# Modulation chunks of the second block: four pairs with four buffers instead of eight pairs with two

## What was changed

The 16 chunks go beside the first four pairs, four to a pair, into four buffers: the two of before, the first 2048 columns of `acc` and columns 2048 to 4095 of `tmp`. The zero tile of the first PSUM matmuls moves from `tmp` to the output buffer, which is cleared anyway. SyncE's loop over the pairs is unrolled, and VectorE's loop is split after four pairs. The loads of the last four pairs carry no chunks.

```diff
--- before.py
+++ after.py
@@ -890,7 +890,8 @@
                     if k == 0:
                         for j in (3, 4):
                             pool.wait_ge(sem(f"ada2_used{j}"), len([i for i in range(ADA2_AHEAD) if i % 5 == j]))
-                        pool.memset(acc[:, 2 * D:6 * D], 0.0)
+                        for j in range(2):
+                            pool.memset(acc[:, (2 + 2 * j) * D:(4 + 2 * j) * D], 0.0).then_inc(sem(f"ada2_side_used{2 + j}"), 1)
 
                 @block.tensor
                 def _(pe):
@@ -1314,7 +1315,7 @@
             oh = tmp[:, 1024:1280].rearrange("p (t n) -> p t n", t=NT)
             ohw = tmp[:, 1280:1536].rearrange("p (t n) -> p t n", t=NT)
             pT = tmp[:, 1536:1792]
-            zero = tmp[:, 1792:1792 + 512]
+            zero = outb[:, 0:512]
             y_ps, gate_ps, up_ps, out_ps = ps[0:4], ps[4], ps[5], ps[6:8]
             n = f"{k}"
 
@@ -1348,7 +1349,7 @@
 
             def load_spared(sp, pair, it, par):
 
-                if not isinstance(it, int):
+                if not isinstance(it, int) or it > 1:
                     sp.wait_ge(sem("gate_used" + n), it - 1)
                 for e in SPARE:
                     load_weights(sp, e, 0, pair, par)
@@ -1370,16 +1371,12 @@
                         sides(sp, 0)
 
                     load_spared(sp, 1, 1, 1)
-                    with sp.Fori(1, NP // 2) as i:
-                        for par in (1, 0):
-                            it = 2 * i - par
-                            load_spared(sp, it + 1, it + 1, 1 - par)
-                            load_rest(sp, it, it, par)
-                            if sides is not None:
-                                sides(sp, it)
+                    for it in range(1, NP - 1):
+                        load_spared(sp, it + 1, it + 1, (it + 1) % 2)
+                        load_rest(sp, it, it, it % 2)
+                        if sides is not None and it < ADA2_PAIRS:
+                            sides(sp, it)
                     load_rest(sp, NP - 1, NP - 1, 1)
-                    if sides is not None:
-                        sides(sp, NP - 1)
                     rounds = sp.value_load(rounds_i[0:1, 0:1], min_val=1, max_val=ROUNDS)
                     with sp.If(rounds > 1):
                         with sp.Fori(1, rounds) as q:
@@ -1432,7 +1429,7 @@
                                 last.then_inc(sem("y_done" + n), 1)
 
 
-                    pe.wait_ge(sem("moe_zero" + n), 1)
+                    pe.wait_ge(sem("out0_done" + n), 1)
                     for b in range(4):
                         pe.matmul(y_ps[b][:, :], zero[:, 0:P], zero, start=True, stop=False, skip_group_check=True)
                     pe.wait_ge(sem("oh_done" + n), 1)
@@ -1531,21 +1528,18 @@
                         v.wait_ge(sem("down_used" + n), it + 1)
                         v.tensor_copy(outb[:, 0:512], out_ps[0][:, :]).then_inc(sem("out0_done" + n), 1)
 
-                    v.memset(zero, 0.0).then_inc(sem("moe_zero" + n), 1)
+                    v.memset(outb[:, 0:512], 0.0).then_inc(sem("out0_done" + n), 1)
                     slots_of(0)
                     v.memset(pT, 0.0).then_inc(sem("pT_done" + n), 1)
-                    v.memset(outb[:, 0:512], 0.0).then_inc(sem("out0_done" + n), 1)
                     v.memset(outb[:, 512:1024], 0.0).then_inc(sem("out1_done" + n), 1)
                     if sides is None:
                         with v.Fori(0, rounds * NP) as it:
                             body(it, None)
                     else:
-                        with v.Fori(0, NP) as it:
+                        with v.Fori(0, ADA2_PAIRS) as it:
                             body(it, sides)
-                        with v.If(rounds > 1):
-                            with v.Fori(NP, rounds * NP) as it:
-                                body(it, None)
-                        v.nop()
+                        with v.Fori(ADA2_PAIRS, rounds * NP) as it:
+                            body(it, None)
 
                     def y_of(g):
                         return tmp[:, 2304 + g * 512:2304 + (g + 1) * 512] if g < 3 else tmp[:, 0:512]
@@ -1562,21 +1556,26 @@
                             xs = x3[:, t, h * 512:(h + 1) * 512]
                             v.tensor_tensor(xs, xs, y_of(g - 1), ALU.add).then_inc(sem("x_new" + n), 1)
 
+        ADA2_PAIRS = 4
+        ADA2_SIDE = [side[:, 0:2 * D], side[:, 2 * D:4 * D], acc[:, 0:2 * D], tmp[:, 2 * D:4 * D]]
+
         def ada2_side(eng, it):
 
-            for j in range(2):
-                ws = ada2_slot(j)
-                before_ = len([i for i in range(ADA2_AHEAD) if i % 5 == j])
-                cols = slice((2 + 2 * j) * D, (4 + 2 * j) * D)
-                if eng is nc.sync:
-                    eng.wait_ge(sem(f"ada2_used{j}"), it + before_)
-                    eng.dma_start(ws, inp["ada_w_2"][0][bass.ds(it * P, P), cols]).then_inc(sem(f"ada2_loaded{j}"), 16)
-                else:
-                    a = acc[:, cols]
-                    eng.wait_ge(sem(f"ada2_loaded{j}"), 16 * it + 16 * (before_ + 1))
-                    eng.wait_ge(sem(f"ada2_used{j}"), it + before_)
-                    eng.scalar_tensor_tensor(a, ws, cond[:, bass.ds(it + KC, 1)], a, ALU.mult, ALU.add).then_inc(
-                        sem(f"ada2_used{j}"), 1)
+            for r in range(2):
+                for j in range(2):
+                    n_, ws = 2 * r + j, ADA2_SIDE[2 * r + j]
+                    cols = slice((2 + 2 * j) * D, (4 + 2 * j) * D)
+                    if eng is nc.sync:
+                        if it:
+                            eng.wait_ge(sem(f"ada2_side_used{n_}"), it + r)
+                        eng.dma_start(ws, inp["ada_w_2"][0][(2 * it + r) * P:(2 * it + r + 1) * P, cols]).then_inc(
+                            sem(f"ada2_side_loaded{n_}"), 16)
+                    else:
+                        a = acc[:, cols]
+                        eng.wait_ge(sem(f"ada2_side_loaded{n_}"), 16 * it + 16)
+                        eng.wait_ge(sem(f"ada2_side_used{j if r else 2 + j}"), it + 1)
+                        eng.scalar_tensor_tensor(a, ws, cond[:, bass.ds(2 * it + (KC + r), 1)], a, ALU.mult, ALU.add).then_inc(
+                            sem(f"ada2_side_used{n_}"), 1)
 
         route(0, 16, True)
         if until > 4:
```

## The program it belongs to

```python
cond = silu(c_2)                       # 1024 values
mod  = cond @ ada_w_2 + ada_b_2        # ada_w_2: 1024 x 6144, columns in six vectors of 1024
sh1, sc1, gt1, sh2, sc2, gt2 = split(mod, 6)   # used by the second block only

# first block's experts: top 2 of 16, D = 1024, hidden size 512
hid = silu(einsum('td,edf->tef', t, w_gate)) * einsum('td,edf->tef', t, w_up)
y   = einsum('tef,efd->td', hid * gates, w_down)
```

## The kernel as it stood

| | before |
|---|---|
| median of 3 runs | 1484.38 us (1478.32 to 1486.15) |
| the profiled execution's own time | 1484.08 us |
| its span in the profile | 1482.3 us |
| TensorE busy (matmul) | 1160.5 us, 78% |
| VectorE busy | 529.3 us, 36% |
| ScalarE busy | 260.9 us, 18% |
| memory read | 403.92 MB, 273 GB/s over the span |
| transfer rate in slices 9 to 13 of 40 (37 us each) | 428, 426, 427, 430, 427 GB/s |

### One profiled run, no edit

One profiled execution on the slowest core, in us unless ns is written; L12 is line 12 of the kernel. 1 busy time (PEld: TensorE's weight loads), 2 busy tenths in 40 slices (PEclk: granted clock), 3 DMA queues, 4 the chain that ended last, 5 costly groups with the idle time before them and its releaser, 6 DMA issues. The chain is left out here.

```text
span 1482.3 us, 17064 instructions
## 1 busy us (share of the span) xinstructions
PE 1160.5 (78%) x6643; PEld 688.1 (46%) x6643; DVE 529.3 (36%) x1312; ACT 260.9 (18%) x654; POOL 41.6 (3%) x100
## 2 busy tenths in 40 slices
PE   2799688998899979788999997867666576566656
PEld 2688536443343347466777776543221221222212
DVE  5369573232233320665744446233011011010111
ACT  1233202111111220323522220011100100101000
POOL 0000000000000020000011100000000000000000
PEclk9999795999999979888999997878887887878888
DMA  9667954799999773022101101753999999999995
GB/s 346 233 253 263 413 191 183 296 428 426 427 430 427 298 270 118 17 98 74 57 2 57 58 16 44 281 234 139 421 422 422 422 422 422 422 422 422 422 421 232
DMA packets 78635, 405.72 MB, mean 274 GB/s; under 512 B 14231, under 2 KB 15444, under 8 KB 45812
## 3 DMA queue, kind: packets, MB, share of 16 engines
q1 hardware_dynamic: 78580, 404.98, 67.9%
HBM read 403.92 MB, written 1.05 MB: 273 GB/s over the span
## 5 line engine op out<-in xcount | busy, mean ns | idle before, releaser
L1049 PE MATMUL ps<-ring,hT_sb 128*32 128x512 f32 x768 | 117.0, 766 | 72.4 <-DMA ring<-in_expert_w_gate 42.1
L1412 PE MATMUL ps<-ring,hT_sb 128*64 128x512 f32 x448 | 117.6, 609 | 7.3 <-DMA ring<-in_expert_w_gate 5.5
L1049 PEld LDWEIGHTS ps<-ring,hT_sb 128*32 128x32 f32 x768 | 28.7, 136 | 154.4 <-issue 91.8
L1049 PE MATMUL ps<-side,hT_sb 128*32 128x512 f32 x256 | 42.6, 826 | 36.3 <-DMA side<-in_expert_w_up 18.5
L529 PE MATMUL ps<-hT_sb,ring 128*128 128x256 f32 x256 | 63.2, 398 | 7.7 <-ACT hT_sb L335 7.7
L1412 PEld LDWEIGHTS ps<-ring,hT_sb 128*64 128x64 f32 x448 | 36.4, 140 | 60.1 <-issue 52.9
L1061 PE MATMUL ps<-ring,tmp 128*32 128x512 f32 x384 | 49.6, 662 | 18.4 <-DMA ring<-in_expert_w_down 18.4
L1115 ACT ACTIVATE hT_sb<-ps,modc 128x128 f32<-128x128 f32 x72 | 27.1, 457 | 190.6 <-PE ps L1032 190.6
L1153 DVE TENSOR_TENSOR tmp<-ps,tmp 128x512 f32<-128x512 f32 x8 | 5.5, 692 | 153.4 <-ACT tmp L1123 153.4
L529 PEld LDWEIGHTS ps<-hT_sb,ring 128*128 128x128 f32 x256 | 48.8, 198 | 18.7 <-DVE hT_sb L328 7.7
L1622 PE MATMUL ps<-hT_sb,ring 128*128 128x256 f32 (+1 forms) x240 | 56.3, 392 | 1.4 <-DVE gate_rows L1801 1.4
(11 more groups left out here) (495 smaller groups left out, 1888.3 us busy)
## 6 DMA issues: line engine op xcount, KB each, us to landing
ring<-in_expert_w_gate SPq DMA_DIRECT2D x12, 4096.0 KB, 34.5
ring<-in_expert_w_up SPq DMA_DIRECT2D x12, 4096.0 KB, 34.7
ring<-in_expert_w_down SPq DMA_DIRECT2D x12, 4096.0 KB, 34.1
side<-in_ada_w SPq DMA_DIRECT2D x42, 1024.0 KB, 13.8
ring<-in_expert_w_down SPq DMA_DIRECT2D x16, 2048.0 KB, 17.5
ring<-in_expert_w_up SPq DMA_DIRECT2D x16, 2048.0 KB, 19.8
ring<-in_expert_w_gate SPq DMA_DIRECT2D x12, 2048.0 KB, 20.9
ring<-in_w_in SPq DMA_DIRECT2D x9, 2048.0 KB, 8.9
```

What stands on the lines that cost most here:

```text
L1049: last = pe.matmul(bank[es, :], xg[:, c, es], w[:, e, c % 4, :], start=(c == 0), stop=(c == KC - 1))
L1412: last = pe.matmul(bank[e * SLOTS:(e + 1) * SLOTS, :], xg[:, c, e * SLOTS:(e + 1) * SLOTS], dst(e, j, par)[:, c, :], start=(c == 0), stop= ...
```

## Timing with the edit

Run time went up by 0.58%.

The changed kernel takes 1493.42 us (median of 20 runs, 1484.46 to 1498.09) against 1484.41 us (1476.62 to 1487.30): ratio 1.0058, 95% interval 1.0041 to 1.0076, 6 to 11 us slower. The forecast was no change, 1485.5 us.

What follows compares the result with a forecast made beforehand. The prediction took the expert stage as bound by its transfers from about the third pair on. TensorE 0.5 us late at pair 7 plus 1 us for the clock, about +1.5 us, gave 1485.5 us, range 1478 to 1492.

Steps and rivals of the forecast that it cites:

- what bounds the stage: Expert stage: bound by its transfers from about the third pair to the last, the rate standing at 423 GB/s from 295 us.
- when pair 7's gate lands: Pair 7's gate matrix lands where it did, near 484 us: 4.9 us more transfers ahead of it, 4.9 us given back.
- the idle time at the start: Start of the stage, 255 to 265 us: queue at 64 GB/s, room for 3.6 MB; two more chunks there give back 4.9 us.
- pairs 4 to 7 need 29.5 us of transfers each: Pairs 4 to 7: 29.5 us of transfers and 29.6 us of TensorE each, so TensorE reaches pair 7 about 0.5 us late.
- the two paces: Per pair in pairs 4 to 7: transfers 29.5 us for six matrices, TensorE 29.6 us from gate to gate.
- the clock: After waits of about 10 us at pairs 3 and 4, TensorE may resume at a lower clock: 1 us added.
- VectorE: VectorE's 9.2 us per pair for four chunks, 4.62 us for two, fit between the hidden copy and the next scatter.
- the tail: Last two chunks after the last down matrix: free, since transfers end near 508 us and TensorE is busy to 515.
- The stated way to a slower end: Clock drop after pair 4's wait lasts and first extra chunks miss the early idle time: 4.9 plus about 4 us, 1493 us.

## Afterwards

### Why the forecast of no change was wrong

**The main cause.** The first expert stage became 7.9 us longer (256.9 to 264.8 us from the first gate matmul to the last scatter), because all 16 chunks now lie ahead of pair 4's gate matrices, where eight did before. TensorE waits 3.4, 7.5 and 6.4 us for those of pairs 2, 3 and 4, and is held last at pair 4, 142.2 us into the stage. From there it has four pairs of its own work at 29.9 us each, which no early transfer can shorten. Before, the last real wait was at pair 6, 196.0 us into the stage, with 60.9 us to go. The stage ends when the last held pair's gate has landed and the work behind it is done. In the table, times are in us from the first gate matmul; a pair is held when TensorE waits for its gate matrix:

| chunks beside pairs 0 to 7 | last held pair | its gate product starts | work behind it | stage |
|---|---|---|---|---|
| 2 2 2 2 2 2 2 2 (before) | 6 | 196.0 | 60.9 | 256.9 |
| 4 4 4 4 0 0 0 0 (the change) | 4 | 142.2 | 122.7 | 264.8 |
| 4 2 2 2 2 2 2 0 | 6 | 195.9 | 62.2 | 258.1 |
| 4 1 1 1 1 2 2 4 | 6 | 186.8 | 63.4 | 250.1 |
| 4 4 4 4 0 0 0 0, VectorE's work cut | 4 | 142.3 | 123.2 | 265.5 |
| 2 4 4 4 2 0 0 0 | 5 | 177.8 | 90.8 | 268.6 |

Each row adds up by its making; what the six kernels show is that both parts can be told ahead. The work behind pairs 6, 5 and 4 is 60.9, 90.8 and 120.8 us, 29.9 us a pair, plus up to 2.5 us where the last held gate product ran slow. The gate times follow from the bytes: a chunk is 2.46 us of transfers (1.05 MB at 427 GB/s), and two chunks more beside pair 0 are free. In the kernel before, the gate products of pairs 4, 5 and 6 start at 127.4, 161.7 and 196.0 us. The change puts eight chunks more ahead of pair 4's gate, two of them free: 127.4 + 6 x 2.46 = 142.1, measured 142.2. The same sum gives 196.0 for the deal that begins 4 2 2 (measured 195.9), 186.2 for 4 1 1 (186.8) and 176.5 for 2 4 4 (177.8).

**Right: what bounds the stage, and when pair 7's gate lands.** The forecast said that two chunks moved into the idle time at the start pay for two more ahead of pair 7, so that its gate matrix lands where it did. It landed 225.3 us into the stage instead of 225.5. With those two chunks taken out of the idle time (2, 4, 4, 4, 2, 0, 0, 0 chunks beside the eight pairs), the stage grew by another 3.8 us, against 4.9 us forecast for 2.1 MB at 427 GB/s.

**Wrong: that pairs 4 to 7 need 29.5 us of transfers each, so that TensorE reaches pair 7 only 0.5 us late.** This is the step that failed. The forecast never worked out when pair 4's gate lands and how much of TensorE's own work lies behind it; it took the two paces as equal. Each pair's loads include a gate matrix for the pair after next; behind pair 6 there is none, so from pair 4's gate to pair 7's gate the queue carries 12.6 + 12.6 + 10.5 MB and not three times 12.6. Pair 7's gate landed 476.1 - 393.0 = 83.1 us after pair 4's, where the forecast had 88.5. TensorE took 484.8 - 393.0 = 91.8 us for the same three pairs, where it had 88.8. So TensorE came 8.7 us late instead of about 0.5 (the two paces as read give 0.3), where in the kernel before it came 0.6 us late. The difference, 8.1 us, less the 0.2 us by which the gate landed sooner, is the 7.9 us. The spare time of the transfers in the last pair is of no use, because TensorE's own pace is the limit there and the loads wait for it: the queue fell to 397 and 357 GB/s in the last 20 us before its loads ran out, while TensorE was busy throughout.

**Partly right: the clock.** The forecast added 1 us for a lower clock after long waits, which it put at about 10 us each at pairs 3 and 4; they were 3.4, 7.5 and 6.4 us at pairs 2 to 4. Pair 4's gate product took 9.0 us instead of 7.1, so 1.9 us of the loss. After pair 3's 7.5 us wait the granted clock was 0.50, which is 1.2 GHz, and the matmuls took 1.06 to 1.12 us; from 359.6 us on it was 1.00, 2.4 GHz, and they took 0.59 us. That slow start does not count, since TensorE then waits 6.4 us for the next gate anyway. The other 1.0 us of the three pairs is a pair's length, read as 29.6 us and measured as 29.9 us from one down product to the next: the forecast took the start of pair 7's weight load (484.24) for that of its matmul (484.67). The Trainium skill, "Perfetto Trace Analysis", section "Matmul Optimizations", says that the matmul engine scales its power with its use, so that matmuls should run back to back. The 9.0 us after a wait against 7.1 us without one agree, with the exceptions told at the end. The sum itself, +1.5 us, would have been 1485.9 us; the forecast wrote 1485.5.

**Right, and no part of the loss: VectorE, the tail, the code.** With VectorE's work on the chunks cut from 2.35 to 0.23 us a piece the stage still took 265.5 us. With the chunks spread as 4, 2, 2, 2, 2, 2, 2, 0 over the same buffers and the same unrolled issue the kernel took 1486.3 us, ratio 1.0014 to the kernel before (0.9988 to 1.0039). There no chunk arrives behind the last down matrix, and yet the stage, 258.1 us, is not shorter than before: the tail was free.

**The stated way to a slower end** had the right time, 1493 us, for the wrong reason. It needed the first extra chunks not to fit the idle time, and they did: the queue ran at 428 GB/s from 245 to 255 us, and the last of the four chunks, issued at 240.0 us, landed after 12.3 us, at 252.3, where the first gate product ended at 257.9.

The opposite deal is the strongest support. With 4, 1, 1, 1, 1, 2, 2, 4 chunks, the same bytes and the same work, the stage took 250.1 us and the kernel 1471.9 us (the kernel before, run beside it, 1482.7), ratio 0.9913 (0.9884 to 0.9941). Of the 10.8 us between the medians the stage, read in one execution of each kernel, explains 6.8; the other 4 stay open.

### What to carry to other kernels

Where a stream of transfers feeds an engine whose own pace per step is about the same, do not compare totals, and do not look at the last step alone. Take for every step the landing of its data plus the engine's work still to come; the largest of these sums is the end (in the kernel before 161.7 + 90.8, 196.0 + 60.9 and 225.5 + 30.9 us for pairs 5, 6 and 7, nearly level; after the change 142.2 + 122.7 for pair 4). Optional bytes belong behind the last data that the engine waits for, as far as buffers and the tail allow. Time that the engine loses early was not caught up here by transfers that were early later.

### What was not expected of the hardware

Two levels showed in the time of the code ahead of the stage. The first gate matmul of the stage started at 250.4 and 250.9 us in two profiled executions and at 258.0 to 258.6 us in the other four. The change is hardly the reason: two of these kernels differ in nothing but the list of chunks, 2, 4, 4, 4, 2, 0, 0, 0 (250.4) and 4, 2, 2, 2, 2, 2, 2, 0 (258.2). Part of it is in the router's matmuls, first the kernel before, then the changed one:

```profile
225.93 6.86 PE L351 MATMUL ps<-tmp,hT_sb 128*128 128x20 f32 x32
```

```profile
222.44 3.85 PE L351 MATMUL ps<-tmp,hT_sb 128*128 128x20 f32 x32
```

The same 32 instructions take 6.86 us at a granted clock of 0.50 and 3.85 us at 0.86 and then 0.99, and they start 3.5 us apart. One profiled execution of each kernel can hide a change of this size: here 7.9 us in a stage against 7.8 us ahead of it. What decides the level in a given execution was not tried, and each kernel was profiled once.

The clock did not fall after every wait. After 2.4 to 9.2 us of waiting for a gate matrix the next product was usually slow (8.4 to 10.1 us, against 7.1). But after 2.84 us ahead of pair 6 in the kernel before it took 7.09 us, and so it did after 3.54 us ahead of pair 2 in the run with VectorE's work cut. With 4, 1, 1, 1, 1, 2, 2, 4 chunks the first matmul after a wait of 1.7 us took 0.64 us. The length of the wait alone does not tell which it will be.
